# Weight slabs at four different byte offsets, activations at multiples of 128 bytes

### What does this kernel compute?

```python
def conv_ffn(u, w_up, conv_w, conv_b, w_down):
    h = u @ w_up.astype(u.dtype)                      # 1024 -> 2 * 2816
    h = causal_depthwise_conv(h, conv_w, conv_b)      # width 3
    gate, val = jnp.split(h, 2, axis=-1)
    return (jax.nn.silu(gate) * val) @ w_down.astype(u.dtype)   # 2816 -> 1024

def reference(x, ...):
    for i in range(DEPTH):
        ...
        x = x + rms_norm(mix, norm_mix_post[i])
        f = conv_ffn(rms_norm(x, norm_ffn_pre[i]), ffn_w_up[i], ffn_conv_w[i], ffn_conv_b[i],
                     ffn_w_down[i])
        x = x + rms_norm(f, norm_ffn_post[i])
    return x
```

### What does the change do?

The buffers of `w_hi` and `w_lo` get 32 more elements. A slab of the up or down product is laid into them at an offset: in layer 0, 64 bytes for even slabs and 8 for odd ones, in layer 1, 16 bytes for even and 96 for odd; all other slabs stay at 0. `eps` grows from 8 to 64 bytes, by which `y`, `act`, `wf` and `wdt` start at multiples of 128 bytes, and `tmp` 64 bytes past one. `block_product` gets the slab's number where it got the buffer's. Instructions, their order and their waits stay.

```diff
-        w_hi = [sb(f"w_hi{s}", [P, SLAB], F32R) for s in range(2)]
-        w_lo = [sb(f"w_lo{s}", [P, SLAB], F32R) for s in range(2)]
+        ROOM = 32
+        w_hi_room = [sb(f"w_hi{s}", [P, SLAB + ROOM], F32R) for s in range(2)]
+        w_lo_room = [sb(f"w_lo{s}", [P, SLAB + ROOM], F32R) for s in range(2)]
...
-        eps = sb("eps", [P, 2])
+        eps = sb("eps", [P, 16])
...
+        AT_UP = [(16, 2), (4, 24)]
+        AT_DOWN = [(16, 2), (4, 24)]
+
+        def slab_at(n):
+            for l in range(2):
+                if S_UP[l] <= n < S_DOWN[l]:
+                    return AT_UP[l][n % 2]
+                if S_DOWN[l] <= n < S_DOWN[l] + DOWN_SLABS:
+                    return AT_DOWN[l][n % 2]
+            return 0
+
+        def slab_parts(n):
+            at = slab_at(n)
+            return w_hi_room[n % 2][:, at:at + SLAB], w_lo_room[n % 2][:, at:at + SLAB]
+
...
         def w_parts(n, i=0):
             if isinstance(i, int) and n + 2 * i in ASIDE:
                 return wf_hi[ASIDE[n + 2 * i]], wf_lo[ASIDE[n + 2 * i]]
-            return w_hi[n % 2], w_lo[n % 2]
+            return slab_parts(n)
...
-        def block_product(pe, dst, slot, j):
-            wh, wl, c = by_cols(w_hi[slot]), by_cols(w_lo[slot]), slice(j * P, (j + 1) * P)
+        def block_product(pe, dst, n, j):
+            wh, wl, c = *(by_cols(t) for t in slab_parts(n)), slice(j * P, (j + 1) * P)
...
-                    block_product(pe, bank[:, 4 + q, :], (S_UP[l] + s) % 2, j).then_inc(blk_done, 1)
+                    block_product(pe, bank[:, 4 + q, :], S_UP[l] + s, j).then_inc(blk_done, 1)
```

More of the change, by code:

```diff
@@ L410, in block_pe @@
                 pe.wait_ge(lo_ready, slab + 1)
-            block_product(pe, bank[:, conv_bank(n), :], slab % 2, n % 2).then_inc(blk_done, 1)
+            block_product(pe, bank[:, conv_bank(n), :], slab, n % 2).then_inc(blk_done, 1)
         def tap_act(act, n):
@@ L617, in z_pe @@
                 pe.wait_ge(gate_ready, p)
-            block_product(pe, bank[:, Z_BANK, :], n % 2, p % 2).then_inc(z_done, 1)
+            block_product(pe, bank[:, Z_BANK, :], n, p % 2).then_inc(z_done, 1)
         def squares_added(p):
```

### What did one profiled run look like?

The page is one execution under the profiler, slowest core; times in us unless marked ns, Lnnn a source line. Parts: engine busy times, 40 slices in busy tenths (PEclk is TensorE's granted clock), DMA queues, the critical chain, the costliest instruction groups (busy, mean ns, idle before and its releaser), DMA issues.

```text
span 1183.4 us, 14741 instructions
## 1 busy us (share of the span) xinstructions
PE 1152.4 (97%) x5780; PEld 961.7 (81%) x5780; DVE 671.7 (57%) x766; ACT 522.6 (44%) x614; POOL 32.7 (3%) x87
## 2 busy tenths in 40 slices
PE   5999999999999999999999999999999999999997
PEld 5877888888788898888888888899888888888885
DVE  4567777878743666556555422387565565552214
ACT  5467676767522544434443211265444344341112
POOL 5000000000100000000000000000000000000000
PEclk9999999999999999999999999999999999999999
DMA  8142343433322413233223322511323323323221
GB/s 281 51 139 74 123 132 118 125 125 126 103 96 78 141 38 125 89 106 106 83 95 106 107 92 86 184 48 42 119 72 106 106 73 104 106 94 114 77 71 71
DMA packets 85227, 122.26 MB, mean 103 GB/s; under 512 B 4150, under 2 KB 71198, under 8 KB 85182
## 3 DMA queue, kind: packets, MB, share of 16 engines
q1 hardware_dynamic: 84592, 121.37, 30.6%
q10 hardware_dynamic: 590, 0.25, 0.1%
HBM read 119.44 MB, written 2.16 MB: 103 GB/s over the span
## 4 chain that ended last, share of the span: by engine, by line
PE 93%; DVE 3%; ACT 2%; DMA 1%; issue 0%; SPq 0%; DVEq 0%; ACTq 0%
PE bank L883 28%; PE bank L269 19%; PE bank L271 19%; PE bank L270 19%; PE bank L655 2%; PE bank L664 1%; DMA raw<-in_ssd_w_in 1%; PE bank L609 1%; DVE w_lo L266 1%; PE bank L582 1%; PE bank L342 1%; DVE tmp L389 1%; DVE stage L333 0%; PE bank L1043 0%; ACT stage L321 0%
## 5 line engine op out<-in xcount | busy, mean ns | idle before, releaser
L269 PE MATMUL bank<-h_hi,w_hi 128*128 128x512 f32 (+1 forms) x1024 | 393.5, 384 | 4.1 <-DVE h_lo L354 4.1
L271 PE MATMUL bank<-h_hi,w_lo 128*128 128x512 f32 (+1 forms) x1024 | 389.8, 381 | 0.0
L270 PE MATMUL bank<-h_lo,w_hi 128*128 128x512 f32 (+1 forms) x1024 | 389.6, 380 | 0.0
L266 DVE TENSOR_TENSOR w_lo<-raw,w_hi 128x2048 fp32r<-128x2048 f32 x91 | 208.5, 2291 | 229.4 <-ACT w_hi L261 229.2
L389 DVE SCALAR_TENSOR_TENSOR tmp<-bank,par,tmp 128x511 f32<-128x511 f32 (+2 forms) x248 | 185.3, 748 | 132.0 <-ACT tmp L380 119.2
L261 ACT ACTIVATE w_hi<-raw 128x2048 fp32r<-128x2048 f32 x91 | 173.4, 1905 | 175.4 <-PE bank L883 158.1
L269 PEld LDWEIGHTS bank<-h_hi,w_hi 128*128 128x128 f32 x1024 | 193.7, 189 | 41.9 <-DVE w_lo L266 3.5
L271 PEld LDWEIGHTS bank<-h_hi,w_lo 128*128 128x128 f32 x1024 | 193.7, 189 | 36.9
L270 PEld LDWEIGHTS bank<-h_lo,w_hi 128*128 128x128 f32 x1024 | 193.9, 189 | 35.1
L380 ACT ACTIVATE tmp<-bank,par 128x512 f32<-128x512 f32 x112 | 86.6, 774 | 264.7 <-PE bank L271 264.7
L883 PE MATMUL bank<-w_hi,act_hi 128*128 128x512 f32 x352 | 110.7, 395 | 0.0
(11 more groups left out here) (163 smaller groups left out, 1001.6 us busy)
## 6 DMA issues: line engine op xcount, KB each, us to landing
raw<-in_ffn_w_up SPq DMA_DIRECT2D x44, 1024.0 KB, 5.0
raw<-in_ffn_w_down SPq DMA_DIRECT2D x22, 1024.0 KB, 4.8
raw<-in_ssd_w_in SPq DMA_DIRECT2D x20, 1024.0 KB, 5.7
decay<-ac_dram SPq DMA_DIRECT2D x16, 512.0 KB, 3.7
raw<-in_ssd_w_out SPq DMA_DIRECT2D x8, 1024.0 KB, 4.9
from_start<-ac_dram SPq DMA_DIRECT2D x32, 128.0 KB, 3.8
xres<-in_x SPq DMA_DIRECT2D x4, 512.0 KB, 8.1
result<-xres SPq DMA_DIRECT2D x4, 512.0 KB, 2.6
```

The lines of the kernel that those rows point to most:

```text
L266: dve.tensor_tensor(lo[:], raw[n % 2][:], hi[:].bitcast(F32), ALU.subtract).then_inc(lo_ready, 1)
L269: pe.matmul(dst, wh, xh, start=first, stop=False, **kw)
L270: pe.matmul(dst, wh, xl, start=False, stop=False, **kw)
L271: return pe.matmul(dst, wl, xh, start=False, stop=last, **kw)
```

### What were the times without the change?

| | |
|---|---|
| median of 3 runs | 1185.78 us (1185.51 to 1186.49) |
| profiled execution, its own time | 1185.13 us |
| span of its profile | 1183.4 us, granted clock 0.996 |
| TensorE matmuls | busy 1152.4 us, 97% |
| TensorE weight loads | busy 961.7 us, 81%, beside the matmuls |
| VectorE / ScalarE | 671.7 us, 57% / 522.6 us, 44% |
| chain that ended last | PE 93%, VectorE 3%, ScalarE 2%, DMA 1% |

### What did the forecast say?

TensorE was taken to bound the kernel where the change acts, through its step from matmul to matmul. Sum: 1185.8 - 10.1 + 10.1 + 1.1 - 0.4 = 1186.5 us, range 1176 to 1198.

### Did it help?

The kernel now needs 0.79% more time.

The changed kernel takes 1194.65 us (median of 4 runs, 1194.32 to 1197.41) against 1185.66 us: 0.79% slower, ratio 1.0079, 95% interval 1.0064 to 1.0094. The profiled execution took 1194.72 us, with a span of 1193.0 us where the kernel before had 1183.4.

What follows compares the result with a forecast made beforehand.

Steps and rivals of the forecast that it cites:

- a saving of 10.1 us in the down and output products: 1056 down and 384 y matmuls save about 7 ns each once act and y start at 0: 10.1 us.
- a cost of 10.1 us in the up product: Up stage: 1,440 matmuls of 512 columns at 8, 16 or 96 bytes pay 7 ns each: 10.1 us.
- only the step can change it: TensorE, busy throughout where the change acts: no work or wait moves, so only the step, through start addresses, changes the time.
- the 7 ns between the down and the up matmuls: Down against up steps, 232.6 and 225.7 ns: the difference taken as the price of act and y at 96 bytes.
- the rival of 1197 us: Down's 7 ns comes from changing bank every matmul; nothing saved, up still pays: 1197 us; slower overall given 0.46.
- down slabs at odd offsets: Down product, slabs as the moving operand: no price known, taken as zero.
- 64 bytes are free and 8, 16 and 96 cost 7 ns: Up stage: 480 matmuls at 64 bytes taken as free, 1,440 at 8, 16 or 96 pay 7 ns each.
- the dt weights' 230.0 ns at 96 bytes: 512-column dt steps, 230.0 ns at 96 bytes past a multiple of 128, against 226.3 for the slab behind at 0.
- the slabs set aside: 288 matmuls of 256 columns coming to 0 cost 3.9 ns each, 1.1 us; one slab of 96 goes back, 0.4 us.

Runs made afterwards that it cites:

- run 443: Not a run's label: in "both run 443 matmuls per 100 us" it is verb and count, for the up and down stretches with aligned operands.

### Why the outcome lay inside the range while the sum's terms did not hold

The forecast was 1186.5 us, practically no change, from a saving of 10.1 us in the down and output products and a cost of 10.1 us in the up product; the time was 1194.65 us, 0.79% slower. The range, 1176 to 1198 us, reached from below the fastest kernel measured (1177.3 us) to above the change. That the time lay in it says little for the sum, of which two terms failed.

The main cause: TensorE is never idle in the up and down products, and the distance from one matmul's start to the next depends on where the two operands lie relative to each other, modulo 256 bytes. With both at the same place it is 226.7 ns for 512 columns; at the other places that were tried it is 229 to 235 ns, but for slabs 16 bytes off that came behind slabs 224 bytes off. The change moved 1,920 up matmuls off the good place (+6.3 us in layer 0, +3.5 in layer 1) and, in the down product, moved `act` to the good place but the slabs off it. Without its slab offsets, and with buffers grown by 256 bytes instead of 128 so that all operands stay at the same place modulo 256, the kernel takes 1177.9 us; with the four offsets put back, 1195.6 (one run).

A rival is that the slabs got in the way of ScalarE and VectorE, which write them from `raw`, as `raw` stands at `h`'s place modulo 256 in every kernel. The step speaks against it: with the slab buffers alone moved by 64 bytes, the 559 up steps of layer 0 during which neither engine wrote a slab averaged 233.3 ns, as did the 400 others, and in the down product the step fell from 233.3 to 226.7 ns when `act` was moved and slabs and `raw` were not.

Steps of the up stage with 512 columns, by how far the slab (the stationary operand) stands past `h` (the moving one) modulo 256 bytes, over all kernels run:

| distance | 0 | 8 | 16 | 64 | 96 | 128 | 136 | 144 | 192 | 224 |
|---|---|---|---|---|---|---|---|---|---|---|
| ns | 226.7 | 230.7 | 233.4 or 226.9 | 233.3 | 234.2 | 232.4 | 233.3 | 233.2 | 229.0 | 233.2 |

The down product, where `act` is the stationary operand, fits when counted the same way, `act` past the slab: 229.2 ns at 192 in the change, 233.3 at 224 in the kernel before, 233.3 at 64 with the slab buffers moved by 64 bytes. But with the four offsets and 256 bytes of room, two of the first five even slabs of layer 0's down stage, all at 192, took 233.4 ns and the others 229.

Point by point:

- That TensorE bounds the kernel and that only the step can change it: right. (The forecast read the steps from counts in 100 us, 225.7 and 232.6 ns; the start times give 226.7 and 233.3, so the first is 1 ns low and the 7 ns between them hold.) Up and down stages are filled to 100% before and after, and their differences (+8.5 us) make most of the 9.6 us by which the profiled span grew.
- That the 7 ns between the down and the up matmuls of the kernel before (233.3 and 226.7 ns) are the price of act at 96 bytes: right. With nothing changed but the alignment of `act` and `y`, the down steps fell from 233.3 to 226.7 ns and the kernel took 1177.51 us instead of 1185.46. The bank, changed at every matmul, costs nothing: 226.7 ns is reached with it, and the rival of 1197 us, which rested on it, came within 2.4 us of the time but not by the cause. The saving was 8 us, not 10.1: the output stage, counted for 2.7 us, gave 0.3 in that profile, where its first slab took 1.4 us longer, and 1.8 to 1.9 in two other kernels with both operands at the same place modulo 256.
- That down slabs at odd offsets, as the moving operand, cost nothing: this is the step that made the time longer than forecast. It was set to zero for want of a row. With `act` aligned and the slabs moved, down slabs run at 229 to 235 ns, so the two down stages gain 1.3 us where the alignment alone gains 6.9: the zero was 5.6 us. The moving operand's place counts as the stationary's does, since it is their distance that counts.
- That 64 bytes are free and 8, 16 and 96 cost 7 ns: wrong, and by luck the up term came out at 9.8 us for 10.1, as two errors cancel. 64 bytes cost 6.6 ns, in every slab (with no room, and all slab buffers 64 bytes past `h` modulo 256, every up slab took 233.3 ns and the kernel 1202.0 us). Of the ten slabs at 16 bytes nine cost nothing in the change, but only behind slabs 224 bytes past `h`; with all slabs of layer 1 given 16 bytes, and with 256 bytes of room, they took about 233.4 ns.
- The room itself was not seen as a change at all: that every buffer still starts at a multiple of 128 hid that 128 bytes of room put the odd buffers 128 bytes off `h` modulo 256. Room without any offset took 1189.8 us against 1177.5 (1187.4 in the profiled execution; the rest is in no trace), and only odd slabs paid (232.4 ns in the up stage); with 256 bytes of room it took 1177.9. What matters is the place modulo 256 bytes, not 128, and the kernel before, which had its two slab buffers at one place modulo 256, could not show it.
- That the dt weights' 230.0 ns at 96 bytes measure what 96 bytes cost: wrong. At a multiple of 128 they still took 230.0 ns.
- That the 256-column steps of the slabs set aside go from 116.1 ns to 120.0 when these slabs come to the good place: right; there the good place is the slower one.

The Trainium skill, page "TensorE: Matmul & The Clock Gate", section "Part 2: What happens when you issue a matmul", says that the engine has two independent read ports, one for the moving and one for the stationary operand. The runs show that the step nevertheless depends on the distance between the two operands, by 6.7 ns of 226.7 in the commonest case; whether that arises at the ports, none of them shows. The Trainium skill, page "SBUF — State Buffer", section "SBUF: two separate sides", says that TensorE, ScalarE and VectorE's own pair of ports never wait on anyone. With aligned operands this case agrees: VectorE is busy 59% in the up stretch and 22% in the down stretch, and both run 443 matmuls per 100 us.

What stays open: by what mechanism the distance acts, and what it is that carries over from slab to slab. In the up stage distances other than the ten of the table were not tried, and the values at 8, 96, 144 and 192 bytes come from kernels that were run once.

### What carries over to other kernels?

When a stream of matmuls of 512 columns, each with its own weight load, fills TensorE, try the stationary and the moving operand at the same place modulo 256 bytes, for every buffer of a rotation (with 256 columns the order was reversed here); it was worth 0.65% over the kernel before and 1.4% over the change. Padding a buffer moves all that is allocated behind it: print the addresses modulo 256, since a few bytes of a small tensor (here 8 bytes of `eps`) shift large ones. An operand whose move has no row to price it is not a zero in the sum, above all if the same quantity has just been given a price for its partner.

### What did the runs show of the hardware that was not expected?

- At the full granted clock the step for 512 columns is 226.7 ns = 544 periods of 2.4 GHz at the good place, 32 over the columns, and 233.3 ns = 560 in the commonest bad case, 48 over. The Trainium skill, page "TensorE: Matmul & The Clock Gate", section "Wait — 56ns, not 53.3ns?", has 215.7 ns for back-to-back matmuls of 512 columns; no up or down stage of any kernel here, where each matmul has its own weight load, went below 226.7.
- The absolute place did not matter at the one other that was tried: with every tensor moved by 64 bytes the kernel took 1177.3 us, with `act`, `y`, `h` and slabs at 192 modulo 256 and all up and down steps at 226.7 ns.
- The step depends on what ran before. The same slab addresses (16 bytes past `h`) ran at 233.4 ns behind slabs 144 or 96 bytes past `h` and at 226.9 behind slabs 224 bytes past it, and either pace held for the 48 matmuls of a slab. The first such slab of the change, behind matmuls of 256 columns, ran at 233.1 ns. At the good place the step recovers: in the input product of the kernel before, where other matmuls come between the blocks of 24, the first six or seven steps of a block are longer on average and the rest 226.7 ns.
- With 256 columns the order is reversed: 116 to 117 ns at 224 bytes past `h`, 113 to 118 at 64, 120.0 at 0.
